# Small token tiles of three projections on column halves and quarters of TensorE

**Profiler page.** The page is one execution under the profiler, slowest core; times in us unless marked ns, Lnnn a source line. Parts: engine busy times, 40 slices in busy tenths (PEclk is TensorE's granted clock), DMA queues, the critical chain, the costliest instruction groups (busy, mean ns, idle before and its releaser), DMA issues.

```text
span 3227.6 us, 54112 instructions; the slowest of 8 cores (3195.1 to 3227.6 us)
## 1 busy us (share of the span) xinstructions
PE 3153.1 (98%) x20303; PEld 1903.1 (59%) x20303; DVE 1414.5 (44%) x2017; ACT 1141.9 (35%) x1958; POOL 148.1 (5%) x265
## 2 busy tenths in 40 slices
PE   6999999999999999999999999999999999999998
PEld 4874655555555566666666446545666666654443
DVE  0694888413001133232222562476665565641117
ACT  0111111112211688888878322212333333320000
POOL 1101000000000001111110000000000000000000
PEclk9999999999999999999999999999999999999999
DMA  9758886686859558668886449546333333356445
GB/s 127 117 94 168 128 149 117 140 151 125 167 95 135 135 153 187 158 166 161 170 165 173 140 142 159 109 145 157 79 79 64 69 79 79 68 95 149 111 131 192
DMA packets 178863, 421.77 MB, mean 131 GB/s; under 512 B 34100, under 2 KB 113252, under 8 KB 163562
## 3 DMA queue, kind: packets, MB, share of 16 engines
q0 software_dynamic: 47648, 214.95, 38.4%
q1 hardware_dynamic: 130960, 203.35, 23.7%
HBM read 486.53 MB, written 117.29 MB: 187 GB/s over the span
## 4 chain that ended last, share of the span: by engine, by line
PE 93%; DMA 5%; DVE 1%; issue 1%; ACT 0%; POOL 0%; another core or an unknown queue 0%; SPq 0%; DVEq 0%; ACTq 0%; POOLq 0%
PE pp L201 55%; PE pp L1949 10%; PE pp L1090 8%; PE pp L1126 7%; PE pp L1458 6%; PE pp L1040 3%; DMA sb_xT<-xq 1%; PE pp L1047 1%; DMA den<-sb_OS 1%; PE pp L1044 1%; DMA sb_XJ<-xk 1%; DMA memkT<-sb_MKF 0%; PE pp L1489 0%; DMA sb_WR<-wgq 0%; DMA sb_WS<-w_down 0%
## 5 line engine op out<-in xcount | busy, mean ns | idle before, releaser
L201 PE MATMUL pp<-sb_XT,sb_WS 128*128 128x357 bf16 (+1 forms) x4992 | 761.4, 315 | 1.2 <-DVE sb_XT L1499 1.2
L1151 ACT ACTIVATE sb_PT<-pp 128x780 bf16<-128x780 f32 x768 | 624.1, 821 | 83.3 <-PE pp L1090 41.3
L201 PEld LDWEIGHTS pp<-sb_XT,sb_WS 128*128 128x128 bf16 x4992 | 485.1, 97 | 274.0 <-issue 1.3
L201 PE MATMUL pp<-sb_WV,sb_XJ 128*128 128x384 bf16 (+2 forms) x3072 | 455.5, 311 | 0.0
L1090 PE MATMUL pp<-sb_QH,sb_KALL 78*128 78x390 bf16 (+2 forms) x1920 | 390.5, 297 | 2.7 <-ACT sb_KST L512 1.1
L201 PEld LDWEIGHTS pp<-sb_WV,sb_XJ 128*128 128x128 bf16 x3072 | 301.2, 98 | 151.8 <-issue 1.9
L1126 PE MATMUL pp<-sb_PT,sb_VH 128*65 128x390 bf16 (+2 forms) x1920 | 383.9, 297 | 6.5 <-DVE sb_DB L1196 5.1
L201 PE MATMUL pp<-sb_XJ,sb_WK 128*128 128x512 bf16 x1600 | 351.1, 381 | 6.4 <-DMA sb_XJ<-xk 6.4
L611 DVE SCALAR_TENSOR_TENSOR sb_ACC<-sb_CIN,sb_wc,sb_ACC 128x1040 f32<-128x1040 f32 x232 | 301.3, 1299 | 0.0
L201 PEld LDWEIGHTS pp<-sb_XJ,sb_WK 128*128 128x128 bf16 x1600 | 157.0, 98 | 193.5 <-issue 9.9
L1899 ACT ACTIVATE sb_CB<-sb_HB,sb_bff,sb_wff 128x1072 f32<-128x1072 f32 x88 | 112.7, 1281 | 400.0 <-DVE sb_HB L1923 400.0
(11 more groups left out here) (249 smaller groups left out, 2431.8 us busy)
## 6 DMA issues: line engine op xcount, KB each, us to landing
sb_WS<-w_up POOLq DMA_DIRECT2D x22, 2048.0 KB, 12.8
sb_XJ<-xk POOLq DMA_DIRECT2D x16, 2048.0 KB, 23.5
xkb<-sb_XJ SPq DMA_DIRECT2D x14, 2048.0 KB, 31.6
sb_BXJ<-xkb POOLq DMA_DIRECT2D x56, 512.0 KB, 5.3
vr<-sb_VST SPq DMA_DIRECT2D x16, 1040.0 KB, 25.9
sb_VH<-vr SPq DMA_DIRECT2D x60, 260.0 KB, 4.6
sb_KALL<-ktr SPq DMA_DIRECT2D x60, 257.5 KB
ktr<-sb_KST SPq DMA_DIRECT2D x50, 256.0 KB, 15.1
```

Source lines behind the costliest of these rows:

```text
L201: inst = pe.matmul(out, lhsT=l, rhs=r, start=(i == 0), stop=(i == n - 1))
L1151: act.activation(out=PT[r % 4][:, :, 0:390], in_=PP[r % 2][:, :, 0:390], func=AF.Exp).then_inc(*tick("act_e", "exp", r))
```

**Timings so far.**

| | before |
|---|---|
| time, median of 3 runs (lowest, highest) | 3497.86 us (3227.31, 3545.2) |
| profiled execution: its time / span of the slowest core | 3228.64 us / 3227.6 us |
| spans of the cores | 3195.1 to 3227.6 us |
| mean granted TensorE clock of the cores | 0.993 to 0.997 |
| TensorE matmul, busy | 3153.1 us (98%) |
| TensorE weight loads, busy | 1903.1 us (59%) |
| VectorE, busy | 1414.5 us (44%) |
| ScalarE, busy | 1141.9 us (35%) |
| chain of waits, by engine | PE 93%, DMA 5%, DVE 1%, issue 1% |
| chain of waits, lines of the change | L1949 (w_down) 10%, L1458 (w_out, w_mo) 6% |

**Task.**

```python
mix = jnp.concatenate([ca, ob], axis=-1) @ w_out          # (T, 2048) @ (2048, 2048)
x = _layernorm(DEEPNORM_ALPHA * x + mix, g_ln1, b_ln1)
x = _layernorm(DEEPNORM_ALPHA * x + om @ w_mo, g_ln2, b_ln2)   # (T, 2048) @ (2048, 2048)
...
y = (jax.nn.silu(hg) * hv) @ w_down                        # (T, 5632) @ (5632, 2048)
x = _layernorm(DEEPNORM_ALPHA * x + y, g_ln3, b_ln3)
```

**Change tried.** The 48-token tile puts its even contraction chunks on array columns 0 to 47 and its odd ones on columns 64 to 111, with the two partial sums on different partitions of one bank; VectorE adds the second one in a pass of its own. The 32-token tile of w_down uses four column groups of 32 and three extra additions, and it moves from last to fifth of a group's nine tiles.

```diff
@@ project_pe
+                    if ti == 8:
+                        p0 = kc % 2 * 64
+                        inst = pe.matmul(PS[b][p0:p0 + 48, :512], lhsT=lhs(kc), rhs=WS[slots[g]][:, kc, :],
+                                         start=(kc < 2), stop=(kc >= 14), skip_group_check=True, tile_position=(0, p0))
+                    else:
+                        inst = pe.matmul(PS[b][0:nt, :512], lhsT=lhs(kc), rhs=WS[slots[g]][:, kc, :], start=(kc == 0),
+                                         stop=(kc == 15))
@@ project_dve
+                if ti == 8:
+                    dve.wait_ge(*now("dve3"))
+                    dve.tensor_tensor(out=z[0:48, g * 512:(g + 1) * 512], in0=z[0:48, g * 512:(g + 1) * 512],
+                                      in1=PS[pring.of[lab]][64:112, :512], op=ALU.add).then_inc(*tick("dve3", "pev", lab))
@@
-    DT = [(j * 130, 128, j * 128) for j in range(8)] + [(1040, 32, 1040)]
+    DT = [(j * 130, 128, j * 128) for j in range(8)]
+    DT.insert(4, (1040, 32, 1040))
@@ down_part
+                if nt == 32:
+                    p0 = kc % 4 * 32
+                    inst = pe.matmul(PS[b][p0:p0 + 32, :512], lhsT=actt(k0 + kc)[:, c0:c0 + nt],
+                                     rhs=WS[DSLOT[g % 2][kt]][:, kc, :], start=(kt == 0 and kc < 4),
+                                     stop=(kt == 2 and kc >= nk - 4), skip_group_check=True, tile_position=(0, p0))
@@
+    def add_quarters(dst, g, ti):
+        for q in range(1, 4):
+            dve.wait_ge(*now("dve4"))
+            dve.tensor_tensor(out=dst[0:32, :], in0=dst[0:32, :], in1=PS[dring.of[(g, ti)]][32 * q:32 * q + 32, :512],
+                              op=ALU.add).then_inc(*(tick("dve4", "dev", (g, ti)) if q == 3 else tick("dve4")))
@@ down_dve, after the first pass of each group
+            if nt == 32:
+                add_quarters(xb, g, ti)
...
+            if nt == 32:
+                add_quarters(z[:, 1536:2048], 3, ti)
```

More of the change, by code:

```diff
@@ L1457, in project_pe @@
                 for kc in range(15 if split else 16):
-                    inst = pe.matmul(PS[b][0:nt, :512], lhsT=lhs(kc), rhs=WS[slots[g]][:, kc, :], start=(kc == 0),
-                                     stop=(kc == 15))
+                    if ti == 8:
[5 more added lines that the diff above has]
+                                         stop=(kc == 15))
                 if not split:
@@ L1515, in project_dve @@
                                          scalar=ALPHA, in1=PS[pring.of[lab]][0:nt, :512], op0=ALU.mult,
-                                         op1=ALU.add).then_inc(*tick("dve3", "pev", lab))
+                                         op1=ALU.add).then_inc(*(tick("dve3") if ti == 8 else tick("dve3", "pev", lab)))
+                if ti == 8:
+                    dve.wait_ge(*now("dve3"))
+                    dve.tensor_tensor(out=z[0:48, g * 512:(g + 1) * 512], in0=z[0:48, g * 512:(g + 1) * 512],
+                                      in1=PS[pring.of[lab]][64:112, :512], op=ALU.add).then_inc(*tick("dve3", "pev", lab))
                 if g:
@@ L1948, in down_part @@
                     pe.wait_ge(*at("actt", 43))
-                inst = pe.matmul(PS[b][0:nt, :512], lhsT=actt(k0 + kc)[:, c0:c0 + nt],
-                                 rhs=WS[DSLOT[g % 2][kt]][:, kc, :], start=(kt == 0 and kc == 0),
-                                 stop=(kt == 2 and kc == nk - 1))
+                if nt == 32:
[3 more added lines that the diff above has]
+                                     stop=(kt == 2 and kc >= nk - 4), skip_group_check=True, tile_position=(0, p0))
+                else:
+                    inst = pe.matmul(PS[b][0:nt, :512], lhsT=actt(k0 + kc)[:, c0:c0 + nt],
+                                     rhs=WS[DSLOT[g % 2][kt]][:, kc, :], start=(kt == 0 and kc == 0),
+                                     stop=(kt == 2 and kc == nk - 1))
         if 2 in kts:
@@ L1974, in down_dve @@
             dve.scalar_tensor_tensor(out=xb[0:nt, :], in0=xb[0:nt, :], scalar=ALPHA, in1=PS[dring.of[(g, ti)]][0:nt, :512],
-                                     op0=ALU.mult, op1=ALU.add).then_inc(*tick("dve4", "dev", (g, ti)))
+                                     op0=ALU.mult, op1=ALU.add).then_inc(
+                *(tick("dve4") if nt == 32 else tick("dve4", "dev", (g, ti))))
+            if nt == 32:
+                add_quarters(xb, g, ti)
             same(("dz", n), ("dev", (g, ti)))
@@ L1984, in down_dve @@
                                      in1=PS[dring.of[(3, ti)]][0:nt, :512], op0=ALU.mult, op1=ALU.add).then_inc(
-                *tick("dve4", "dev", (3, ti)))
+                *(tick("dve4") if nt == 32 else tick("dve4", "dev", (3, ti))))
+            if nt == 32:
+                add_quarters(z[:, 1536:2048], 3, ti)
             dve.wait_ge(*now("dve4"))
```

**After the run.** The edit saved 0.97% of the run time.

| | before | after |
|---|---|---|
| runs of the prediction's comparison, lowest to highest | 3227.31 to 3545.2 us (4 runs) | 3190.96 to 3198.89 us (4 runs) |
| median | 3364.15 us | 3194.24 us |
| ratio, undisturbed runs only | | 0.9903, 95% interval 0.9889 to 0.9916 |
| profiled execution, slowest core's span | 3227.6 us | 3193.9 us |
| from the first weight load of w_down to the end, median of the 8 cores | 352.7 us | 325.6 us |

The kernel became 1.0% faster. The last two rows of the table are read core by core, from the first record of the line in the trace, which is a weight load.

The account below looks back on a forecast made before the run. The prediction took TensorE, busy 98% of the span, as the bound nearly everywhere. 3228.6 - 11 (halves in w_out, w_mo) - 24 (w_down's quarters) + 2 (last tile) = 3196 us, pulled up to 3198, range 3182 to 3240.

Parts of the forecast that it names:

- These go one after another: w_down's 32-token tile: weight loads of 98 ns in series, 44 taking 4.3 us; saving 21 us instead of 29, estimated 24.
- 1.5 us of new idle time twice: w_out and w_mo: transposes behind the 48-token tile wait for the cast, leaving 11 of 14 us saved.
- VectorE's additions: One more addition for a half, three for quarters, 0.67 us each; slack of w_down's full tiles behind the small one absorbs it.
- The last tile: End of w_down: now a 128-token tile with the same evicting chain and a fourfold store, 2 us more.
- The strongest way to the other side: Split tiles: matmuls on different columns run serially, nothing saved, longer last store, shape-change losses; about 3236 us, chance a third.

**Why the time came close while two terms of the prediction missed.**

The main cause of the measured gain is that matmuls on different column quarters run side by side. The 32-token tile of w_down takes 2.49 us and not 9.60, with its matmuls starting in fours, and the stretch from w_down's first weight load to the end fell from 352.7 to 325.6 us. With w_down's part alone the kernel took 0.9915 of before, with both parts 0.9903. With all of the tile's chunks on one quarter, in the same narrow shape, the stretch was 353.6 us again; with only the order of the tiles changed it was 354.0. So neither the shape nor the order carries the gain.

**The size.** The prediction was 3198 us with a range of 3182 to 3240, from a sum of 3196; the runs gave 3194. Two of its terms were off, in opposite directions, so the closeness is luck.

**"These go one after another": wrong.** The prediction took a weight load of 98 ns as a floor and put the tile at 4.3 us at worst, the saving at 21 to 29 us, 24 in the sum. The loads on different quarters overlap as the matmuls do, four of 96 ns each within 216 ns, all of them over the 128 rows of the array. Four tiles gave 4 x (9.60 - 2.49) = 28.4 us.

**"1.5 us of new idle time twice": too small, the step that failed.** The prediction halved the 48-token tile's matmuls correctly (13.99 to 7.09 us, twice) and let the transposes behind them start when ScalarE's cast ends. They also need a bank that ScalarE empties with a copy of 1.01 us, and this copy comes after the cast in its order. The waits were 2.49 and 2.87 us, 5.4 in all, on every core, against 3.0 in the sum; the two copies are 2.0 us of the difference. The clock came on top, at nothing in the sum. Behind the wait of 2.49 us the granted clock fell to 0.50 for 3.3 us on the profiled core. The stretch from the 48-token tile to the transposes two tiles behind took 42.85 us before, 38.49 on the two cores that kept their clock and 39.90 to 40.18 on the other six: 1.4 to 1.7 us lost where it fell. In w_mo it fell on four cores. So 13.8 us of shorter matmuls became 8.3 us by the waits where the clock held, and 6.7 us on the median core; the longer stretch from w_out to w_down fell by 5.3 us. The sum had 11. With the transposes moved behind 16 more matmuls 2.7 us came back. That shows that the waits and the falls of the clock cost time. Another part moves to the next tile: the small tile's own transposes then waited 1.96 us in w_out, again for the copy behind the cast.

**VectorE's additions.** The prediction counted on slack of the full tiles behind the small one to absorb them. This held for w_down: VectorE lagged by 4.4 us at the small tile and was waiting for TensorE again, by 2.67 us, before the last. That the lag would have cost time with the small tile in last place was not tried.

**The last tile.** The prediction put a full tile in last place at 2 us more; with the order alone changed it was 1.3 us. With it, w_down's stretch should fall by 28.4 - 1.3 = 27.1 us, as it did.

**The strongest way to the other side,** streams on different columns served one after another, at a third of the chances, did not come about: the tile took 2.49 us. Its little loss at each change of array shape is there in the trace of before, at 0.1 us: on core 4 the first matmul of w_down's 32-token tile starts 309 or 310 ns after the last of the full tile ahead of it, and the next full tile 311 or 312 ns after the small one's last, where 215 or 216 ns lie between nearly all others.

In sum, the loss in w_out and w_mo that the prediction missed (4 to 6 us) and the gain in w_down that it missed (about 5 us, 27.1 against 24 - 2) cancelled.

**What to carry to other kernels.**

Here a matmul with 32 or 48 stationary columns took as long as a full one (379 ns, one started every 216 ns), and splitting its contraction over column groups cost one more addition of 0.69 us on VectorE for each further group. A TensorE-bound tile ran 3.9 times as fast on quarters and twice as fast on halves. Place the shortened tile where the engines behind it have slack, and list everything that the next step on TensorE waits for, the copy that frees its bank as well as its input. Order the chunks in turn over the groups: runs of four on one group cost little (2.72 us for the tile against 2.49), blocks of eleven much (7.06 us).

**What the runs showed of the hardware.**

- Chunks in turn over four quarters start 3 to 4 ns apart in fours, a group of four each 216 ns (tile 2.49 us). In runs of four on one quarter they start 13 to 17 ns apart, four each 216 ns (tile 2.72 us), and threes at the end of the tile. In blocks of eleven the tile took 7.06 us and on one quarter 9.60 us.
- In the blocks of eleven the next quarter started when eight of a quarter's matmuls had started, so with three waiting, and 6 ns after the eighth; matmuls on different quarters then started out of program order (chunk 33 at 3161.44 us, chunk 30 at 3161.65). On halves, pairs started 4 or 5 ns apart, every 216 ns.
- Alike waits had unlike consequences for the clock. After the same 2.49 us without matmuls in w_out the granted clock fell on six cores of one execution (0.50 for 3.3 us on the profiled one) and stayed at 1.00 on two. After 2.87 us later in the same kernel it stayed at 1.00 on the profiled core. With the transposes moved back, a wait of 1.96 us on all 8 cores was followed by a fall on two (a mean of 0.58 over 3 us on one of them).
- A change of array shape between two tiles of w_down cost 0.1 us: 309 to 312 ns from start to start in the kernel before (core 4), against 215 or 216 ns nearly everywhere else.
